# Two transformer blocks on one core: the second model's mixer outputs and residual turned token-major, its 1/rms applied after the products, waits per pair of chunks, deeper weight rings, and other byte offsets for the matmul operands

## The edit

- **Output products of the second model** become token-major (`gemm_t` in place of `gemm_b`): the weight load holds 128 tokens of the source, and 512 output features of the weights are streamed, into four banks (2 token halves by 2 feature halves). A tile is 24 matmuls of 512 columns. The last two tiles are done bank by bank, so that the first bank is complete 36 matmuls before the end.
- **The residual** is token-major too (`Xt`, over `Y`). `join` replaces the two norms between halves: squares with their sums on ScalarE straight from PSUM (a row sum per token, no matmul), the weight row from a broadcast load (`rows`, 8 loads of 512 KB from the new input `rows_in`, plus one row of 4 KB for the convolution's bias), root and reciprocal per token half, the sum into `Xt`, 16 transposes on TensorE back to feature-major, and `H_hi`/`H_lo` from them without the 1/rms.
- **The deferred 1/rms** (`x_inv`) is computed behind that. `spread` (2 matmuls after the phase's second tile) lays it along the free axis; ScalarE copies it to `Rb`. In feed-forward, convolution and the gates of retention VectorE multiplies both banks of a tile by `Rb` (`scaled_tile`, 512 elements) into `sil`, and ScalarE works on `sil`. Retention's rotation tables are multiplied by it once; token-major evacuations take it as ScalarE's scale, in two instructions of 256 in place of one of 512.
- **`enter`** at the start of the second model makes `H` from `X` with no norm, and turns `X` behind the first tile.
- **Waits per pair of chunks** (`source_ready`): an output product's tile waits only for its own two chunks, in both models. In the first model `gemm_b` still waits for the last `a_evac`, whose banks it writes.
- **Rings.** `w_raw` and `w_lo` become one ring of 5 (the low part is written over the raw tile), `w_hi` one of 4. The load of tile t waits until TensorE is done with tile t-5. ScalarE may cast tile t when tile t-4 is done (before: t-3).
- **Convolution:** `CONV_V = 4`, five taps beside each projection tile.
- **Addresses.** `H_hi` and the arena (`A`, `S`) begin 192 bytes behind the weights modulo 512, `H_lo` 320 bytes, so 128 further on than `H_hi`.
- **Output** is stored token-major in two halves.

```diff
-CONV_V = 5
+CONV_V = 4
 DIAGS = 8
 RING = 3
+HI_RING = 4
+LO_RING = 5
 AHEAD = 2
 TW = 2048
+ALTERNATE = (0, 2, 1, 3, 4, 6, 5, 7)
...
-        norm("M", "post", w=4 * i + 1)
-        norm("lat", "pre", w=4 * i + 2)
-        ffn(f"f{i}")
-        gemm_b("A", FC, "m", (f"f{i}", FC))
-        norm("M", "post", w=4 * i + 3)
+        join(4 * i + 1, 4 * i + 2)
+        ffn(f"f{i}", late=True)
+        gemm_t("A", FC, (f"f{i}", FC))
+        join(4 * i + 3, 4 * i + 4 if i < 3 else None)
...
+        sb("apart", [P, 48])
         H_hi = sb("H_hi", [P, C, T], F32R)
+        sb("apart_lo", [P, 32])
         H_lo = sb("H_lo", [P, C, T], F32R)
...
-        base = -(-nc.sbuf_base // 32) * 32
-        sb("arena", [P, ARENA // 4 + 8])
+        base = w_at + 192
+        while base < nc.sbuf_base:
+            base += 512
...
-                    else:
-                        sp.wait_ge(lo_done, o + 1)
-                sp.dma_start(w_raw[:, t % RING, :], weights[place]).then_inc(loaded[t % RING], 16)
...
+                if t >= LO_RING:
+                    sp.wait_ge(tile_done, t - LO_RING + 2)
+                sp.dma_start(w_raw[:, t % LO_RING, :], weights[place]).then_inc(loaded[t % LO_RING], 16)
...
+            def source_ready(ph, o):
+
+                at, prev = ph["at"], plan[plan.index(ph) - 1]
+                if prev["kind"] in ("attend", "ada_end"):
+                    pe.wait_ge(ot_lo, at["ot"])
+                elif prev["kind"] == "ffn_a":
+                    pe.wait_ge(f_split, RING + at["f"] - FC + 2 * o + 2)
+                elif prev["kind"] == "ret":
+                    pe.wait_ge(r_split, 8 * (at["rt"] - 1) + o + 1)
+                else:
+                    pe.wait_ge(c_lo, 2 * o + 2)
...
+                    out = ps[:, 2 * b + fh, :]
+                    begin = o == 0 and k == 0 and not ph["bias"]
+                    end = o == n - 1 and k == 1
+                    mm(out, hi[:, 2 * o + k, tok], w_hi[:, t % HI_RING, cols], start=begin, stop=False,
+                       skip_group_check=True)
+                    mm(out, hi[:, 2 * o + k, tok], w_lo[:, t % LO_RING, cols], start=False, stop=False,
+                       skip_group_check=True)
+                    return mm(out, lo[:, 2 * o + k, tok], w_hi[:, t % HI_RING, cols], start=False, stop=end,
+                              skip_group_check=True)
...
+            def join(ph):
+                if ph["pre"] is None:
+                    return
+                pe.wait_ge(j_sq, 4 * ph["at"]["j"] + 4)
+                pe.wait_ge(j_mw, 4 * ph["at"]["j"] + 4)
+                turn_x(ph)
...
+                        A(junk[:, fh * 512:fh * 512 + 512], ps[:, 2 * b + fh, :], ACT.Square, scale=1.0 / 32,
+                          accum_out=ss[:, b, fh:fh + 1]).then_inc(j_sq, 1)
+                    act.wait_ge(j_e0, 2 * n + b + 1)
+                    act.wait_ge(j_sq, 4 * n + 2 * b + 2)
+                    A(m_std[:, b:b + 1], ss[:, b, 1:2], ACT.Sqrt, bias=e0[:, b:b + 1]).then_inc(j_std, 1)
...
+                for i, c in enumerate(ALTERNATE):
+                    act.wait_ge(h_turned, 4 * at["e"] + 3 + c // 4)
+                    if i % 4 >= 2:
+                        act.wait_ge(n_lo, C * at["h"] + i - 1)
+                    A(H_hi[:, c, :], ps[:, c // 2, (c % 2) * T:(c % 2) * T + T], ACT.Copy,
+                      scale=par("norm_w", ph["pre"] * C + c)).then_inc(n_hi, 1)
+                mean_square(ph, 1, Xt[:, 1, :])
+                x_root(ph)
...
+                if ph["late"]:
+                    for j in range(FC):
+                        split(ph, 0, j)
+                        if j == 1:
+                            factor_in(ph)
+                        for o in (0, 1) if j == 1 else (j,) if j else ():
+                            act.wait_ge(f_t, ph["at"]["ft"] + o + 1)
+                            A(sil[:, o % RING, 0:T], sil[:, o % RING, 0:T], ACT.Silu).then_inc(f_sil, 1)
+                    return
...
+            def scaled_tile(ph, j, o):
+
+                products(ph, 0, j)
+                if o == 0:
+                    dve.wait_ge(r_in, ph["at"]["sp"] + 1)
+                V.tensor_tensor(sil[:, j % RING, :].rearrange("p (c t) -> p c t", c=2),
+                                ps[:, 4 + j % RING, :].rearrange("p (c t) -> p c t", c=2),
+                                Rb.rearrange("p (o t) -> p o t", o=1).broadcast_to([P, 2, T]),
+                                ALU.mult).then_inc(f_t, 1)
```

More of the change, by code:

```diff
@@ L202, in make_plan @@
         ctx = who == "ctx"
-        norm(who, "ada", l=0, which=0)
+        norm(who, l=0, which=0)
         qkv([("f", 0), ("f", 1), ("q", 0), ("q", 1), ("k", 0)], lambda o: ("ev_in", o),
@@ L508, in three, with h_ready, in_order @@
                 return mm(out, wlo[:, cols], hi, start=False, stop=last, skip_group_check=True)
-            def h_ready(ph, k):
-                before = sum(p["kind"] == "norm" and p["how"] != "post" for p in plan[:plan.index(ph)])
-                pe.wait_ge(n_lo, C * (before - 1) + k + 1)
-            def a_feature(slot, banks, hi, lo, first_of=None):
-                for k in range(C):
+            def h_ready(ph, i):
+                pe.wait_ge(n_lo, C * (ph["at"]["h"] - 1) + i + 1)
+            def in_order(first_of):
+                joined = first_of is not None and plan[plan.index(first_of) - 1]["kind"] == "join"
+                return ALTERNATE if joined else range(C)
@@ L523, in a_feature, with a_token @@
-                return last
-            def a_token(slot, hi, lo, first_of=None):
-                for k in range(C):
+                        last = three(banks[c], w_hi[:, t % HI_RING, :], w_lo[:, t % LO_RING, :], k, cols,
+                                     hi[:, k, :], lo[:, k, :], i == 0 and not (shared and c), i == C - 1)
+                return last
+            def a_token(t, banks, hi, lo, first_of=None, shared=False):
+                for i, k in enumerate(in_order(first_of)):
                     if first_of is not None:
-                        h_ready(first_of, k)
+                        h_ready(first_of, i)
@@ L537, in a_token @@
-                return last
+                        mm(banks[b], hi[:, k, tok], w_hi[:, t % HI_RING, cols], start=i == 0 and not (shared and b),
+                           stop=False, skip_group_check=True)
+                        mm(banks[b], hi[:, k, tok], w_lo[:, t % LO_RING, cols], start=False, stop=False,
+                           skip_group_check=True)
+                        last = mm(banks[b], lo[:, k, tok], w_hi[:, t % HI_RING, cols], start=False, stop=i == C - 1,
+                                  skip_group_check=True)
@@ new lines, in a_token, with apart, together, spread @@
+                return last
+            def apart(slot):
+                return [ps[:, 2 * slot, 0:T], ps[:, 2 * slot + 1, 0:T]]
+            def together(bank):
+                return [ps[:, bank, 0:T], ps[:, bank, T:2 * T]]
+            def spread(ph):
+                pe.wait_ge(x_r, ph["at"]["e"])
+                for b in range(2):
+                    last = mm(ps[:, 7, b * P:b * P + P], x_inv[:, b:b + 1].broadcast_to([P, P]), ident,
+                              start=True, stop=True)
+                last.then_inc(r_bc, 1)
@@ L1038, in qkv @@
                     kind, g, *rest = tile
+                    if which == "dil" and j == 0:
+                        act.wait_ge(x_r, at["e"])
                     products(ph, 0, j)
@@ L1461, in attend, with gemm_t @@
                                     ALU.subtract).then_inc(ot_lo, 1)
+            def gemm_t(ph):
+                for j in range(ph["chunks"] // 2):
+                    split(ph, 0, j)
             def gemm_b(ph):
@@ L1621, in ret @@
                 pool.wait_ge(r_lg, 1)
-                pool.wait_ge(n_lo, C * sum(p["kind"] == "norm" and p["how"] != "post"
-                                           for p in plan[:plan.index(ph)]))
+                pool.wait_ge(n_lo, C * ph["at"]["h"])
+                pool.wait_ge(x_sq, 2 * ph["at"]["e"])
                 for h in range(RET_H):
@@ L1754 @@
     got = r.results[0]["out_dram"]
[L1755 removed]
+    return np.ascontiguousarray(got)[None]
```

593 lines of the change are left out of this document (394 added, 199 removed).

## The program it belongs to

```python
for i in range(DEPTH_2):
    kind, j = i % N_MIXERS, i // N_MIXERS
    hn = _rmsnorm(x, norm_w[i, 0])
    if kind == 0:
        m = _retention_mixer(hn, ret_w_in[j], ret_log1m_decay[j], ret_w_out[j])
    elif kind == 1:
        m = _conv_mixer(hn, conv_w_in[j], conv_b_in[j], conv_w_dw[j], conv_b_dw[j],
                        conv_ln_g[j], conv_ln_b[j], conv_w_out[j], conv_b_out[j])
    else:
        m = _dilated_attention_mixer(hn, attn_w_in[j], attn_w_out[j])
    x = x + _rmsnorm(m, norm_w[i, 1])
    f = _swiglu_2(_rmsnorm(x, norm_w[i, 2]), ffn_w_in[i], ffn_w_out[i])
    x = x + _rmsnorm(f, norm_w[i, 3])
return x
```

## Where the time went without the edit

| | |
|---|---|
| timed executions | 3225.8, 3180.36, 3218.86 us; median 3218.86 |
| profiled execution, span | 3216.9 us |
| TensorE busy | 2980.7 us, 93% of the span |
| VectorE, ScalarE, GpSimd busy | 1540.6, 1318.3, 328.6 us |
| mean granted TensorE clock | 0.923 of full |
| chain that ended last | TensorE 88%, VectorE 6%, ScalarE 2%, DMA 2% |

### Its profile

The page is one execution under the profiler, slowest core; times in us unless marked ns, Lnnn a source line. Parts: engine busy times, 40 slices in busy tenths (PEclk is TensorE's granted clock), DMA queues, the critical chain, the costliest instruction groups (busy, mean ns, idle before and its releaser), DMA issues.

```text
span 3216.9 us, 52037 instructions
## 1 busy us (share of the span) xinstructions
PE 2980.7 (93%) x22864; PEld 2845.9 (88%) x22864; DVE 1540.6 (48%) x2174; ACT 1318.3 (41%) x1751; POOL 328.6 (10%) x416
## 2 busy tenths in 40 slices
PE   5889988899899999998999789999999899999998
PEld 4689986899898999988999679999899899989998
DVE  1344444544555544644446854454244444744543
ACT  3343333533555433343334543344244433343432
POOL 0001100010013110230110001000000010204010
PEclk7889988999899999998998989988599899899899
DMA  6545533455355454533553125433042255324452
GB/s 266 185 156 236 223 144 118 158 184 183 119 166 33 157 184 155 185 106 118 184 184 131 40 100 182 178 131 131 1 145 92 87 183 184 138 105 159 143 184 105
DMA packets 65409, 471.33 MB, mean 147 GB/s; under 512 B 7584, under 2 KB 7584, under 8 KB 8736
## 3 DMA queue, kind: packets, MB, share of 16 engines
q1 hardware_dynamic: 63648, 464.85, 39.9%
q0 software_dynamic: 1536, 3.15, 1.7%
HBM read 466.92 MB, written 1.05 MB: 145 GB/s over the span
## 4 chain that ended last, share of the span: by engine, by line
PE 88%; DVE 6%; ACT 2%; DMA 2%; issue 1%; POOL 1%; SPq 0%; POOLq 0%; DVEq 0%; ACTq 0%
PE ps L506 19%; PE ps L507 18%; PE ps L508 18%; PE ps L534 5%; PE ps L535 5%; PE ps L536 5%; PE ps L716 4%; PE ps L580 4%; PE ps L747 3%; PE ps L729 2%; DVE cv L1558 2%; DMA w_raw<-weights_dram 2%; PE ps L544 1%; PE ps L873 1%; PE ps L584 1%
## 5 line engine op out<-in xcount | busy, mean ns | idle before, releaser
L1221 DVE TENSOR_TENSOR w_lo<-w_raw,w_hi 128x2048 fp32r<-128x2048 f32 x389 | 894.1, 2299 | 820.7 <-ACT w_hi L937 820.1
L506 PE MATMUL ps<-H_hi,w_hi 128*128 128x256 f32 x3424 | 987.9, 289 | 45.8 <-DVE H_lo L1290 13.5
L507 PE MATMUL ps<-H_lo,w_hi 128*128 128x256 f32 x3424 | 982.6, 287 | 0.0
L508 PE MATMUL ps<-H_hi,w_lo 128*128 128x256 f32 x3424 | 982.1, 287 | 0.0
L937 ACT ACTIVATE w_hi<-w_raw 128x2048 fp32r<-128x2048 f32 x389 | 742.6, 1909 | 497.1 <-PE ps L508 459.7
L506 PEld LDWEIGHTS ps<-H_hi,w_hi 128*128 128x128 f32 x3424 | 672.4, 196 | 61.3 <-issue 34.2
L507 PEld LDWEIGHTS ps<-H_lo,w_hi 128*128 128x128 f32 x3424 | 672.3, 196 | 0.0
L508 PEld LDWEIGHTS ps<-H_hi,w_lo 128*128 128x128 f32 x3424 | 671.4, 196 | 0.0
L506 PE MATMUL ps<-A_hi,w_hi 128*128 128x256 f32 x1488 | 419.8, 282 | 27.0 <-POOL A_lo L1616 15.2
L507 PE MATMUL ps<-A_lo,w_hi 128*128 128x256 f32 x1488 | 418.3, 281 | 0.0
L508 PE MATMUL ps<-A_hi,w_lo 128*128 128x256 f32 x1488 | 417.9, 281 | 0.0
(11 more groups left out here) (193 smaller groups left out, 2941.9 us busy)
## 6 DMA issues: line engine op xcount, KB each, us to landing
w_raw<-weights_dram SPq DMA_DIRECT2D x437, 1024.0 KB, 4.8
bias_raw<-rel_bias_dram POOLq DMA_DIRECT2D x32, 96.0 KB, 5.8
consts<-consts_in_dram SPq DMA_DIRECT2D x1, 3010.0 KB, 10.9
Y<-ctx_in_dram SPq DMA_DIRECT2D x1, 1024.0 KB, 12.9
X<-x_in_dram SPq DMA_DIRECT2D x1, 1024.0 KB, 14.9
out_dram<-X SPq DMA_DIRECT2D x1, 1024.0 KB, 3.9
params<-params_in_dram SPq DMA_DIRECT2D x1, 361.0 KB, 3.1
```

What stands on the lines that cost most here:

```text
L506: mm(out, whi[:, cols], hi, start=first, stop=False, skip_group_check=True)
L507: mm(out, whi[:, cols], lo, start=False, stop=False, skip_group_check=True)
L508: return mm(out, wlo[:, cols], hi, start=False, stop=last, skip_group_check=True)
L1221: V.tensor_tensor(w_lo[:, slot, :], w_raw[:, slot, :], whole(w_hi)[:, slot, :], ALU.subtract).then_inc(lo_done, 1)
```

## Expected

TensorE was taken as the bound, its matmul streams without a hole, plus about 131 us exposed at seven norms between stages. Eight terms sum to -216 us: 3218.9 - 216 = 3003 us, range 2940 to 3070.

## Measured

The edit saved 7.8% of the run time.

The changed kernel takes 2987.07 us, the median of four executions (2961.27, 3008.47, 2965.67, 3034.14); the kernel before took 3222.33 beside it (3180.36 to 3237.25, four). The ratio of these medians is 0.927; of the faster executions of each kernel alone it is 0.922, 95% interval 0.912 to 0.933: about 7.8% faster.

The account below looks back on a forecast made before the run.

Parts of the forecast that it names:

- 1 joins, hole: Seven places between mixer and feed-forward where TensorE waits on the norm: 5.2 us each after the change, -95 us.
- 2 last norm and store: End of the kernel: 3.9 us to the last residual, then the store, -8 us.
- 3 entry: Start of the second model: 7.5 us becomes about 1.1, less added transposes and queued casts, -5 us.
- 4 waits, feed-forward and retention: Output products no longer wait for all chunks of their source: -13 us in feed-forward, -17 behind retention.
- 5 convolution: TensorE takes a fourth chunk of taps, the sums begin 4 us earlier, the output product waits less: -6 us.
- 6 products of 512 columns: Second model's output products: 1632 matmuls at 216.5 ns replace 3264 of 256 columns, -24 us; bounds -30 and +14.
- 7, 8 `H` streams, spread, restarts: `H` at new offsets drops to the distances of `A` and `S`, -51 us; added `spread` in seven phases, +3 us.
- TensorE waiting for `w_lo`: Sign that the forecast is wrong: TensorE held up by the weights' low part.
- part 8: Added work: `spread` +3 us; feed-forward loop of cast, low part, `scaled_tile`, silu at 5.3 us plus 0.2 handoffs, under 5.65.
- Rival A: `H` matmuls stay at 120 ns, the offset changes nothing: 3054 us, chance 0.24.
- rival B: Dilated attentions' clock falls otherwise: both at full clock 2957 us, chance 0.15; both at half 3049 us, chance 0.06.
- Rival C: Feed-forward's cast, low part, `scaled_tile`, silu loop becomes the bound: 3098 us, or 3219 or more; chance 0.05.

Follow-up runs that it names:

- The late turn: Changed kernel with each join's transposes held until the whole residual is made; profiled span 3083.5 us, both dilated attentions at half clock.
- the first two runs: Kernel before with only the three byte offsets changed, 3220.47 us; changed kernel with the old offsets, span 3111.1 us.

## Looking back

### Why the prediction was right, and where its steps were off

3003 us was forecast, 2987.07 measured. The profiled span fell by 257.9 us, where the sum gave 216; in the spans two attentions differ, in part by chance. By stages of the two traces:

| step | forecast | measured |
|---|---|---|
| 1 joins, hole | -95 | -100 |
| 2 last norm and store | -8 | -9 |
| 3 entry | -5 | -6.5 |
| 4 waits, feed-forward and retention | -30 | -24, and restarts -5 |
| 5 convolution | -6 | +1 |
| 6 products of 512 columns | -24 | -4 |
| 7, 8 `H` streams, spread, restarts | -48 | -49 |
| `A` of the first model | 0 | -9 |
| attentions' clock | 0 | -48, and +5 for one of the first model |

About 9 us more lie in small pieces of the first model. No run takes back the joins or the entry alone: their rows are read from the two traces.

*Joins.* Right: 4.7 us for 5.2, seven times. Eight handoffs and the order of the steps were as written. The forecast left the restart at half clock in and said that it was open; it is gone. The late turn shows that this hangs on the hole and the transposes in it: 2 to 3 us more, and the clock falls at every join. At the length of the change it is likely and not certain: 15 of 70 fell in the other runs.

*Entry.* The -6.5 is the hole alone, 7.6 to 1.1 us. The transposes behind the first tile (1.5 us) and a wait for `w_lo` (1.5 us), which the forecast counted here or not at all, lie in the row of the `H` streams; with them the entry gives -3.5 for -5. TensorE waiting for `w_lo` was one of the signs of a wrong forecast; in the second model it happens this once.

*Waits.* As a difference of two kernels the term held. As the worth of the edit it was too small by half: 62 to 67 and not 30, since part 8 delays the last gates.

*Convolution.* The step that failed put TensorE's taps where they had begun. They begin 6.5 us behind the last projection, not 1.1: the last evacuation stands on VectorE behind a low part (2.28), `scaled_tile` (0.68) and taps that no longer have to be there in time. From the end of the projections to the output product it was 78.1 us and is 79.3. The loss at the start ate what the fourth chunk gained; that TensorE's taps end last was right.

*512 columns.* The step that failed is the term's size. Of the bounds, 213.3 and 240, I took 216.5, from the taps and the half clock, on the ground that a long stream hides the weight load. It measures 228.9 with the offsets of the change and 233.3 with the old ones, so the extra per matmul is 15 to 20 ns, more than that of a 256-column one (6.6 to 13.3). The neighbouring rows were of other operand kinds or of another clock. The estimate from TensorE: Matmul & The Clock Gate of the Trainium skill (Back-to-back issue gap), 215.8, fails with it; the section gives that rule for a single matmul by itself, and this is a stream with a weight load at each.

*`H`.* Right in kind, high in size: 117.8 for feature-major projections, 113.3 or 118.9 for token-major ones. Over all blocks at the full clock the mean fell from 120.4 to 117.8, by 2.6 ns and not 3.8. That is about -34 and not -51. Behind the seven joins of the kernel before the half clock lasted 2.9 to 5.6 us into the projection, 31.0 in all; of these half, 15.5 us, came back, and that makes up most of the rest of the row. The offsets also brought the first model's `A` from 117.8 to 113.3, which I had not counted. Rival A, that offsets do nothing, fell by the first two runs. The prediction drew it also from SBUF — State Buffer of the Trainium skill ("SBUF: two separate sides"), by which TensorE never waits on contention on the engines' side; that an offset changes nothing doesn't follow from it, since the page speaks of one engine waiting for another, and no run shows whether TensorE waits for another engine here. The measured distance of one instruction form is 113.3, 117.8, 118.9 or 120.0 ns; the offsets move it, and something else with them. The prediction's ground for the offsets, a weight load and a stream that touch equal places modulo 512, was not tested: no run shows that 512 bytes are the period.

*Attentions.* The forecast took one dilated attention at half clock, as profiled before, and 46 us for its fall, where the earlier trace rows has 48 (107 and 59). In the profiled execution none was, which is rival B (2957, the profiled span being 2959.0 and the timed runs of that kind 2961 and 2966); 3008 is what one at half clock gives, 2961 + 48. The median, 2987, lies between two kinds of execution and is neither. It agrees with 3003 to 16 us partly by luck: what I overrated (512 columns, `H`, convolution, some 44 us) and what I left out (restarts, the first model, an attention in half the executions) nearly cancel.

*Rival C* was named with the right loop, but put in feed-forward, where it holds (VectorE waits for the cast, TensorE has no hole). It is over its bound in retention's gates, at 6.3 us, with something that its sum didn't have: the low part takes 3.2 us and not 2.30 beside GpSimd's step. Two of its figures don't fit together either: 1.2 us a tile over 88 tiles are 106 us and not 95, and its chance of 0.05 with "a third of it not faster" leaves about 0.98 for faster, not 0.95.

### What to carry to other kernels

Between two normalized stages, keep the residual token-major, so that the sums need no matmul, and take the factor 1/rms out of the way of the next product: together they are -14 us at each of seven boundaries here, the largest part of the gain (the two were not run apart), and the short hole mostly keeps the clock too. After such an edit, the waits per chunk have to be in place: what was deferred delays the last chunks. If executions of one kernel scatter by steps of the same size, look for stages that fall to the half clock before judging an edit by its median; a few matmuls that nobody reads, in a stage's entry, make the comparison sharp, and may be worth their 4 us.

### What the runs showed of the hardware that was not expected

- The distance of two matmuls moves when operands are shifted by 64 to 320 bytes. Feature-major projections: 120.0 ns where `H` and weights begin alike modulo 512, 117.8 at 64 bytes on or at 192 and 320, a mix of 113.3 and 117.8 with both parts at 192. `A` by 256 columns: 117.8 or 113.3 at 64, mostly 113.3 at 192. 512 columns: 233.3 at 64, 228.9 at 192. At the same offsets a whole product can run at 113.3 in one run and at 117.8 in the next, and token-major projections change between 113.3 and 118.9 from block to block. What decides between these, no run here shows.
- The dilated and the neighbourhood attentions mostly keep the clock that they have a few us behind their start until they end: 57.0 or 105.3 us for the same 384 matmuls, 79.5 or 146.5 for the neighbourhood one. One program goes either way. With ten unused matmuls in the entry these stayed at the full clock in both profiled executions, and the four timed ones of each kernel lay within 11 us; five were not always enough to end the scatter. The first model's first two attentions fall late, 31 to 55 us in, with the filling too.
- A hole of 4.7 us with sixteen transposes from 1.5 us on left the clock at full at 62 of 77 joins; with the transposes from 3.7 us on it fell at 7 of 7.
- VectorE's 128x2048 subtraction takes 3.2 us in place of 2.29 beside GpSimd's `A_lo` step of 128x512 in the changed kernel. In the kernel before, the same pair left VectorE at 2.29, and GpSimd's step took 2.8 to 2.9 in place of 1.29. The one that begins later pays: GpSimd began first in all fourteen such pairs of the changed kernel's gates with a step of 1.29, VectorE in all sixteen of the kernel before. GpSimd's `A_hi` step, which has one input, began before VectorE's in these sixteen and cost it nothing (2.29).
